# Streaming w_pq by quad of heads instead of by rows, in a conditioned decoder block on eight cores

## The diff under test

w_pq is laid out so that units 40 to 43 hold the columns of quad 0 (all 1024 rows, two blocks of 128 rows to a unit) and units 44 to 47 those of quad 1. The sub-keys leave the ring for a buffer of their own, loaded just ahead of w_pq, so the ring carries 52 units instead of 53. Query, transposition and scores are computed quad by quad, and VectorE starts on a quad when its scores are copied. The matmuls that spread h over the partitions stand ahead of w_pq instead of behind the scores. The bytes moved are the same.

```diff
--- before.py
+++ after.py
...
@@ -52,8 +52,8 @@
 ROW_MODS = (GT_M, SC_F, SH_F)
 STREAM = (("mod", SC_M), ("mod", SH_M), ("in", "qi"), ("in", "ka"), ("modT", GT_M), ("in", "qa"), ("in", "va"),
           ("in", "kr"), ("modT", SC_F), ("in", "qr"), ("in", "vr"), ("modT", SH_F), ("in", "gr"), ("out", 0), ("pq", 0),
-          ("keys", 0), ("mod", GT_F))
-UNITS_OF = {"mod": 4, "modT": 4, "in": 2, "out": 4, "pq": 8, "keys": 1}
+          ("pq", 1), ("mod", GT_F))
+UNITS_OF = {"mod": 4, "modT": 4, "in": 2, "out": 4, "pq": 4}
 FIRST_UNIT = {}
 
 USER = []
...
@@ -95,6 +95,7 @@
 
         ring = [sb(f"ring{s}", UNIT) for s in range(RING)]
         h = sb("h", KC, TE)
+        keys = sb("keys", 2 * PEER_H, NKEYS)
         keep = sb("keep", KEEP_W)
         tab = sb("tab", TAB_W)
         rows = sb("rows", DQ)
...
@@ -135,7 +136,7 @@
         va, vr = part(TC, 512), part(TC, 512)
         h_spread = part(D, again=True)
         u_prod = part(D)
-        qry, qryT, score = part(512), part(512), part(QUADS * 2, NKEYS)
+        qry, qryT, score = part(QUADS, 2 * P), part(QUADS, 2 * P), part(QUADS * 2, NKEYS)
         cand = [part(PTOP * PTOP) for _ in range(QUADS)]
         hit = [part(2 * PTOP * PTOP) for _ in range(QUADS)]
 
...
@@ -200,13 +201,15 @@
         VALUES = (2, 7)
         INDEX, ISC, LOGITS, PROBT, ATT = 7, 5, 5, 4, 3
         INNER, INNERT, GR, RET, RETT = 3, 4, 5, 6, 4
-        MIXED, SUMS, HFT, QRY, QRYT, SCORE = 5, 6, 4, 2, 7, 3
+        MIXED, SUMS, HFT, QRYT, SCORE = 5, 6, 4, 7, 3
+        QRY = (2, 6)
         SPREAD, EXPERTS = (0, 1), 5
 
 
         c_loaded, keep_loaded, x_loaded = sem("c_loaded"), sem("keep_loaded"), sem("x_loaded")
         rows_cleared, rows_loaded, cols_loaded = sem("rows_cleared"), sem("rows_loaded"), sem("cols_loaded")
         kiwi_loaded, tab_loaded, x_own_loaded = sem("kiwi_loaded"), sem("tab_loaded"), sem("x_own_loaded")
+        keys_loaded = sem("keys_loaded")
         slot_loaded = [sem(f"slot_loaded{s}") for s in range(RING)]
         gathered = [sem(f"gathered{s}") for s in range(RING)]
         u_gathered = [sem(f"u_gathered{i}") for i in range(N_SPLIT)]
...
@@ -284,6 +288,8 @@
                     sp.dma_start(tab[:], tables).then_inc(tab_loaded, 16)
                 if n == FIRST_UNIT["in", "va"]:
                     sp.dma_start(x_own[:], x_rows).then_inc(x_own_loaded, 16)
+                if n == FIRST_UNIT["pq", 0]:
+                    sp.dma_start(keys[:], keys_in).then_inc(keys_loaded, 16)
                 sp.dma_start(unit(n)[:], stream[n]).then_inc(slot_loaded[n % RING], 16)
             sp.wait_ge(out_ready, 1)
             sp.dma_start(out, wide_junk[:]).then_inc(stored, 16)
...
@@ -389,15 +395,17 @@
             e.activation(rs[:], rs[:], ACT.Sqrt).then_inc(x1_root, 1)
             e.wait_ge(hfT_ready, 1)
             copy(hfT[:], ps[:, HFT, 0:T].rearrange("p (i t) -> p i t", i=2), hfT_copied)
-            e.wait_ge(*made(("pq", 0)))
-            copy(qry, ps[:, QRY, :], qry_copied)
-            e.wait_ge(qryT_ready, 1)
-            copy(qryT, ps[:, QRYT, :], qryT_copied)
-            e.wait_ge(*made(("keys", 0)))
-            copy(score, ps[:, SCORE, :].rearrange("p (a n) -> p a n", a=2 * QUADS), score_copied)
             e.wait_ge(spread_ready, 1)
             copy(h_spread[:, 0:512], ps[:, SPREAD[0], :], spread_copied)
             copy(h_spread[:, 512:D], ps[:, SPREAD[1], :], spread_copied)
+            for q in range(QUADS):
+                e.wait_ge(*made(("pq", q)))
+                copy(qry[:, q, :], ps[:, QRY[q], 0:2 * P], qry_copied)
+                e.wait_ge(qryT_ready, q + 1)
+                copy(qryT[:, q, :], ps[:, QRYT, 2 * P * q:2 * P * q + 2 * P], qryT_copied)
+                e.wait_ge(scored, q + 1)
+                copy(score[:, 2 * q:2 * q + 2, :],
+                     ps[:, SCORE, 2 * NKEYS * q:2 * NKEYS * q + 2 * NKEYS].rearrange("p (w n) -> p w n", w=2), score_copied)
             for q in range(QUADS):
                 e.wait_ge(gate_low, q + 1)
                 e.activation(pick_gate[:, q, :], cval[:, q, :], ACT.Exp, bias=low[:, q:q + 1],
...
@@ -636,8 +644,8 @@
 
 
 
-            e.wait_ge(score_copied, 1)
             for q in range(QUADS):
+                e.wait_ge(score_copied, q + 1)
                 for w in range(2):
                     found = first8(val[:, 2 * q + w, :], idx[:, 2 * q + w, :], score[:, 2 * q + w, :])
                 named = 0
...
@@ -928,33 +936,37 @@
             last.then_inc(hfT_ready, 1)
 
 
-            e.wait_ge(hfT_copied, 1)
-            for k in range(KC):
-                n = FIRST_UNIT["pq", 0] + k
-                loaded(n)
-                for g in range(G):
-                    last = e.matmul(ps[quarter(g), QRY, :], hfT[:, k % 2, TO * (k // 2):TO * (k // 2) + TO],
-                                    unit(n)[:, 512 * g:512 * g + 512], start=(k == 0), stop=(k == KC - 1))
-                last.then_inc(units_used, 1)
-            e.wait_ge(qry_copied, 1)
-            for i in range(4):
-                last = turn(QRYT, P * i, qry[:, P * i:P * i + P])
-            last.then_inc(qryT_ready, 1)
-            n = FIRST_UNIT["keys", 0]
-            loaded(n)
-            e.wait_ge(qryT_copied, 1)
-            for i in range(4):
-                for g in range(G):
-                    half = 4 * g + i
-                    last = e.matmul(ps[quarter(g), SCORE, NKEYS * i:NKEYS * i + NKEYS], qryT[:, P * i + TO * g:P * i + TO * g + TO],
-                                    unit(n)[:, NKEYS * half:NKEYS * half + NKEYS], start=True, stop=True)
-            last.then_inc(units_used, 1)
-
-
             for dq in range(G):
                 last = e.matmul(ps[:, SPREAD[dq // 2], DQ * (dq % 2):DQ * (dq % 2) + DQ], spread_w[:, dq, :], hf[:],
                                 start=True, stop=True)
             last.then_inc(spread_ready, 1)
+
+
+            e.wait_ge(hfT_copied, 1)
+            for q in range(QUADS):
+                for k in range(KC):
+                    n = FIRST_UNIT["pq", q] + k // 2
+                    if k % 2 == 0:
+                        loaded(n)
+                    for g in range(G):
+                        first = D * (k % 2) + 2 * P * g
+                        last = e.matmul(ps[quarter(g), QRY[q], 0:2 * P], hfT[:, k % 2, TO * (k // 2):TO * (k // 2) + TO],
+                                        unit(n)[:, first:first + 2 * P], start=(k == 0), stop=(k == KC - 1))
+                    if k % 2:
+                        last.then_inc(units_used, 1)
+                e.wait_ge(qry_copied, q + 1)
+                for w in range(2):
+                    last = turn(QRYT, 2 * P * q + P * w, qry[:, q, P * w:P * w + P])
+                last.then_inc(qryT_ready, 1)
+                e.wait_ge(keys_loaded, 16)
+                e.wait_ge(qryT_copied, q + 1)
+                for w in range(2):
+                    for g in range(G):
+                        at = NKEYS * (2 * q + w)
+                        last = e.matmul(ps[quarter(g), SCORE, at:at + NKEYS],
+                                        qryT[:, q, P * w + TO * g:P * w + TO * g + TO], keys[:, 2 * (2 * g + q) + w, :],
+                                        start=True, stop=True)
+                last.then_inc(scored, 1)
             e.wait_ge(mod_copied, 4)
             modulation(GT_F)
 
...
@@ -1021,8 +1033,8 @@
     source.update({("modT", m): units(w_ada[0][:, m * D:m * D + D].T, 2) for m in ROW_MODS})
     source.update({("in", w): units(w_in[0][:, at[w]:at[w] + 512], 4) for w in W_IN})
     source["out", 0] = units(w_out[0], 2)
-    source["pq", 0] = units(w_pq[0], 1)
-    source["keys", 0] = sub_keys[0].reshape(2 * PEER_H, NKEYS, P).transpose(2, 0, 1).reshape(1, P, UNIT)
+    by_quad = w_pq[0].reshape(D, G, QUADS, 2 * P)
+    source.update({("pq", q): units(by_quad[:, :, q].reshape(D, D), 2) for q in range(QUADS)})
 
     kiwi_cols = list(range(at["ki"], at["ki"] + ATT_D)) + [at["wi"] + G * a + g for g in range(G) for a in range(QUADS)]
     xT = x[0].reshape(T, KC, P).transpose(2, 1, 0)
...
@@ -1031,6 +1043,7 @@
         "c_cols": columns(c[0]),
         "keep_in": keep,
         "stream": np.concatenate([source[part] for part in STREAM]),
+        "keys_in": sub_keys[0].reshape(2 * PEER_H, NKEYS, P).transpose(2, 0, 1),
         "rows_in": np.concatenate([b_ada[0], norm_ffn_g[0], norm_final_g]).reshape(N_ROWS, DQ),
         "cols_in": np.stack([columns(norm_mix_g[0])] + [columns(b_ada[0][m * D:m * D + D]) for m in ROW_MODS], axis=1),
         "kiwi_in": w_in[0][:, kiwi_cols].reshape(KC, P, KIWI).transpose(1, 0, 2),
```

More of the change, by code:

```diff
@@ L85, with build @@
 KIWI = ATT_D + ATT_H
-def build(nc, c_cols, keep_in, xT, stream, rows_in, cols_in, kiwi_in, tables, x_rows, experts, out):
+def build(nc, c_cols, keep_in, xT, stream, keys_in, rows_in, cols_in, kiwi_in, tables, x_rows, experts, out):
     with ExitStack() as ctx:
@@ L250, in build @@
                                                              sem("score_copied"))
```

(3 more changed lines are left out.)

## The computation

```python
def peer_ffn(h, w_pq, sub_keys, u_emb, v_emb):      # 8 heads, 128 sub-keys of 128, 16 picks, 16384 experts
    def block(xb):
        qry = (xb @ w_pq).reshape(t, PEER_HEADS, 2, PEER_HALF)
        sc = jnp.einsum('thpd,hpnd->thpn', qry, sub_keys)
        v1, i1 = lax.top_k(sc[:, :, 0], kk)          # kk = 16
        v2, i2 = lax.top_k(sc[:, :, 1], kk)
        cand = (v1[..., :, None] + v2[..., None, :]).reshape(t, PEER_HEADS, kk * kk)
        cid = (i1[..., :, None] * PEER_NKEYS + i2[..., None, :]).reshape(t, PEER_HEADS, kk * kk)
        top_s, pos = lax.top_k(cand, kk)
        eid = jnp.take_along_axis(cid, pos, axis=-1)
        gate = jax.nn.softmax(top_s, axis=-1)
        act = jax.nn.gelu(jnp.einsum('thkd,td->thk', u_emb[eid], xb), approximate=False)
        return jnp.einsum('thk,thkd->td', gate * act, v_emb[eid])

mod = jax.nn.silu(c) @ w_ada + b_ada                 # sh_m, sc_m, gt_m, sh_f, sc_f, gt_f
...
h = rmsnorm(x, norm_ffn_g) * (1 + sc_f) + sh_f
x = x + gt_f * peer_ffn(h, w_pq, sub_keys, u_emb, v_emb)
return rmsnorm(x, norm_final_g)
```

## Baseline

| | |
|---|---|
| time, median of 3 runs | 289.88 us (289.17 to 290.13) |
| the profiled execution, slowest core | 289.3 us span (cores: 284.7 to 289.3) |
| DMA | 91.82 MB, mean 317 GB/s |
| of it the queue of the stream | 57.72 MB |
| of it the queue of the gathers | 33.90 MB |
| TensorE matmuls | 170.6 us busy (59%) |
| VectorE | 135.8 us busy (47%) |
| GpSimd | 41.0 us busy (14%) |
| ScalarE | 36.9 us busy (13%) |
| chain that ended last | DMA 57%, PE 21%, DVE 9% |

### Its profile

How to read it: one execution, slowest core, us unless ns; L and a number is a source line. 1 busy time by engine, 2 the same in 40 slices (tenths; PEclk the granted TensorE clock), 3 DMA queues, 4 the chain that set the end, 5 groups by cost and what they waited for, 6 DMA issues and landing times.

```text
span 289.3 us, 3360 instructions; the slowest of 8 cores (284.7 to 289.3 us)
## 1 busy us (share of the span) xinstructions
PE 170.6 (59%) x1335; PEld 76.9 (27%) x1335; DVE 135.8 (47%) x349; ACT 36.9 (13%) x88; POOL 41.0 (14%) x44
## 2 busy tenths in 40 slices
PE   3494287994999999967375787007223322423433
PEld 3361146443643464443110062001000000000000
DVE  2033023089952986823300039997454445454642
ACT  2610030000104000132000023031000000000020
POOL 3000000000000000000000005757433234400000
PEclk9999859997799999997966559755555555555555
DMA  6999999999999999999999998999999999999960
GB/s 136 309 326 351 336 346 328 343 351 327 340 340 324 327 340 332 352 339 339 341 341 349 345 330 280 263 317 348 336 344 327 340 338 344 342 339 336 309 220 19
DMA packets 13838, 91.82 MB, mean 317 GB/s; under 512 B 1696, under 2 KB 2096, under 8 KB 3328
## 3 DMA queue, kind: packets, MB, share of 16 engines
q1 hardware_dynamic: 8496, 57.72, 59.7%
q0 software_dynamic: 5328, 33.90, 35.3%
HBM read 91.49 MB, written 0.13 MB: 317 GB/s over the span
## 4 chain that ended last, share of the span: by engine, by line
DMA 57%; PE 21%; DVE 9%; SPq 5%; POOL 3%; issue 3%; ACT 1%; POOLq 0%; DVEq 0%
DMA ring<-stream 33%; PE ps L759 14%; DMA ring<-experts,eid 13%; DMA ring<-experts,half_id 12%; SPq L287 4%; PE ps L767 1%; POOL ring L306 1%; PE ps L749 1%; PE ps L968 1%; POOL ring L315 1%; DVE shared L685 1%; DVE shared L608 1%; PE ps L839 1%; PE ps L936 1%; PE ps L949 1%
## 5 line engine op out<-in xcount | busy, mean ns | idle before, releaser
L968 PE MATMUL ps<-ring,lhs 128*32 128x256 f32 x256 | 34.6, 630 | 68.7 <-DVE lhs L676 62.1
L685 DVE CUSTOM_DVE_ANT_0 shared<-ring,shared 128x1024 f32<-128x1024 f32 x32 | 39.2, 1225 | 41.3 <-DMA ring<-experts,eid 37.3
L306 POOL DMA_INDIRECT ring<-experts,eid x28 | 29.9, 1067 | 199.5 <-PE ps L724 172.8
L759 PE MATMUL ps<-ring,h 128*128 128x512 f32 x128 | 56.2, 595 | 0.0
L968 PEld LDWEIGHTS ps<-ring,lhs 128*32 128x32 f32 x256 | 7.3, 140 | 95.7 <-issue 85.5
L759 PEld LDWEIGHTS ps<-ring,h 128*128 128x128 f32 x128 | 23.8, 190 | 28.4 <-issue 28.3
L481 DVE CUSTOM_DVE_ANT_0 ring<-ring,c_row 128x1024 f32<-128x1024 f32 x24 | 28.0, 1219 | 3.4 <-DMA ring<-stream 3.4
L724 PE MATMUL ps<-ring,c_col 128*32 128x256 f32 x192 | 13.1, 404 | 11.3 <-DMA ring<-stream 11.3
L936 PE MATMUL ps<-ring,hfT 128*32 128x512 f32 x64 | 14.2, 993 | 7.1 <-DMA ring<-stream 6.5
L410 ACT ACTIVATE gelus<-dots 128x1 f32<-128x1 f32 x32 | 6.5, 203 | 82.1 <-DVE dots L685 82.1
L322 ACT ACTIVATE shared<-ps 128x512 f32<-128x512 f32 x13 | 7.3, 596 | 69.9 <-PE ps L767 26.1
(11 more groups left out here) (186 smaller groups left out, 167.6 us busy)
## 6 DMA issues: line engine op xcount, KB each, us to landing
ring<-stream SPq DMA_DIRECT2D x53, 1024.0 KB, 32.3
h<-xT SPq DMA_DIRECT2D x1, 1152.0 KB, 9.2
tab<-tables SPq DMA_DIRECT2D x1, 544.0 KB, 30.5
ring<-experts,eid POOLq DMA_INDIRECT x28, 32.7
kiwi<-kiwi_in POOLq DMA_DIRECT2D x1, 288.0 KB, 10.7
keep<-keep_in SPq DMA_DIRECT2D x1, 139.0 KB, 3.3
x_own<-x_rows SPq DMA_DIRECT2D x1, 128.0 KB, 31.8
ring<-experts,half_id POOLq DMA_INDIRECT x8, 33.8
```

Of the source, the lines that this page charges most:

```text
L306: pool.indirect_dma_start(out=unit(n)[:], out_offset=None, in_=experts, in_offset=bass.IndirectOffsetOnAxis(ap=eid[:, j:j + 1], axis=0)).t ...
L685: e.tensor_tensor_reduce(u_prod, unit(n)[:, 0:D], h_spread, 1.0, 0.0, ALU.mult, ALU.add, dots[:, j:j + 1]).then_inc(dot_ready, 1)
L759: last = e.matmul(ps[:, banks[c], :], h[:, k, P * c:P * c + P], block_w, start=(k == 0), stop=(k == KC - 1))
L968: last = e.matmul(ps[quarter(dq), EXPERTS, 0:DQ], lhs[j % LHS_RING][:], unit(n)[:, first:first + DQ], start=(j == 0), stop=(j == N_GATHERS ...
```

## Forecast, written ahead of the run

The prediction took the kernel to be bound by its DMA engines almost throughout. Idle 1.1 us plus half of 2 us at low rate made 2.1 us off 289.9: 287.8, stated as 287.7 us, range 285.5 to 289.9.

## Timing with the edit

The edit saved 0.58% of the run time.

The changed kernel takes 288.49 us (median of 20 runs, 287.55 to 289.07) against 289.94 us (20 runs) before, so the medians are 1.45 us apart. The ratio worked out from all the runs is 0.9942, with a 95% interval of 0.9927 to 0.9956 (that of the medians is 0.9950): a gain of about half a per cent, clear of the noise. The profiled execution has a span of 286.4 us on its slowest core (cores 284.1 to 286.4; before 284.7 to 289.3). In these two executions the mean over the cores falls from 286.9 to 285.25 us.

A forecast was written before the change was run, and what follows sets the result against it.

The forecast's parts named there:

- the 11 us by which the first gather comes earlier: Handover from stream to gathers: first gather issued near 164.5 us instead of 175.34, 11 us earlier, no gain in itself.
- earlier names of the experts are worth nothing: Naming of the experts: coming earlier gains nothing in itself, as fourteen gathers are ahead of the engines either way.
- The idle time before the first gathers: From 175 to 180 us: engines only 78% busy, 1.1 us idle, which gathers queued beside the stream surely win back.
- The gain from the low rate of the busy engines: From 175 to 190 us: half of the other 2 us, spent busy at a low rate, comes back.
- the second quad is named 7 us earlier: Naming of the second quad's experts: some 7 us earlier than in the kernel before.
- sharing delays the stream's last units at no cost: Last units of w_pq and of the last modulation: their delay by sharing costs nothing, the queue being never empty.
- The rival, that a mix of stream and gathers runs slower: Some 20 us of shared engines at 295 GB/s instead of 340: costs 2.6 us, time 291.4 us; slower given 0.10.

## Review

### Why the prediction was right, and which of its terms was mis-sized

The main cause, shown: the kernel moves the same 91.8 MB through DMA engines that are busy almost all the time, and its time changes by what these engines lose at the handover from the weight stream to the gathers of expert rows. Before, they were idle there for 1.53 us on the mean of the cores (up to 2.85 on one core); after, for 0.30. The shortfall, which is the time lost against a rate of 340 GB/s between 160 and 210 us, fell by 1.64 us, and the median time by 1.45 us (ratio of all runs 0.9942). The cause was tested by closing and opening the hole without the rest of the change. With w_pq, the query weights, left by rows and only the first eight gathers let out early, on made-up row numbers, the time was 288.4 us, that of the changed kernel. With the changed kernel's gathers held back to the end of the stream, the shortfall was 6.89 us above that of the kernel before and the time 7.02 us longer.

The gain is one of the slowest core above all. Over all executions the slowest core's span fell from 288.3 to 286.6 us, the mean core's only from 285.9 to 285.3. In the profiled execution before, the hole was 0.25 us on one core and 2.85 on another, and the five cores with 1.45 us or more had the longest spans (287.4 to 289.3, the others 284.7 to 285.5). The one profiled execution before was longer than usual, so the shortfall and the time agree to about 1 us and not, as the numbers seem to say, to 0.2.

- **That the 11 us by which the first gather comes earlier are no gain in themselves: right.** The first gather went out at 164.24 us on the slowest core (164.5 was forecast) and at 162.5 on the mean of the cores, 12 us earlier than before. With the first gather of the changed kernel held back by another 6 us (to 168.5 us on the mean of the cores), behind the last use of w_pq, the kernel took 288.41 us, against 288.49 without the wait.
- **That earlier names of the experts are worth nothing: right, and tested both ways.** The kernel before, with only its first eight gathers given row numbers made from x so that they could be issued at about 165 us, took 288.4 us, although the experts of its second quad (the second half of the heads) were named at 192.7 us on the mean of the cores, against 193.4 before. The changed kernel with its gathers held back to the end of the stream took 297.1 us, although its second quad was named at 180.3 us.
- **The idle time before the first gathers, put at 1.1 us: about right, with some luck.** It was read on one core, at a DMA share of 0.78 from 175 to 180 us. On the mean of the cores the idle time fell by 1.23 us. The cores differ by a factor of ten, and that the one chosen was near the mean is luck; the shares of all cores should have been read.
- **The gain from the low rate of the busy engines, put at 1.0 us: mis-sized.** I took half of some 2 us that a rate of 252 to 295 GB/s from 180 to 190 us seemed to cost. Over all cores, busy but slow engines cost 1.02 us before and 0.61 after, so the term measured 0.4. The forecast of 2.1 us in all was 1.64 in the traces and 1.45 in the time. One core's GB/s from 180 to 185 us said too much: that core moved 252 GB/s while two others moved 374. That half of it would come back was a guess, and two fifths did.
- **That the second quad is named 7 us earlier: roughly right, and without effect.** It was 9.5 us on the mean of the cores (183.9 against 193.4), 2.8 us between the two cores profiled as slowest. On four of the eight cores a late copy on ScalarE, 171.6 to 176.0 us instead of about 168, put the names off by some 7 us; why it was late is open. With the gathers held behind w_pq the copy was not late, the second quad was named at 180.9 us, 3 us earlier still, and the time did not move.
- **That sharing delays the stream's last units at no cost: right, as far as it was seen.** The last modulation's last unit reached TensorE at 191.48 us on the slowest core, 12 us later than on the slowest core before, and the kernel was faster all the same.
- **The rival, that a mix of stream and gathers runs slower, at 295 GB/s, and costs 2.6 us: it happened only in a small part.** From 165 to 190 us the slowest core moved 321 to 351 GB/s. On the mean of the cores the rate was 331, 322 and 320 GB/s in the three stretches of 5 us from 170 us on, which costs 0.7 us against 340; that is most of what is left of the shortfall (0.91 us) after the change.

What I had not seen is a cost within the change. Its side parts alone (sub-keys in their own buffer ahead of w_pq, the matmuls that spread h ahead of w_pq, w_pq still by rows) took 293.42 us, 1.0122 of the kernel before: 1 MB more ahead of w_pq delays the last unit of w_pq and with it the first gather (both by 3.06 us on core 2), and the hole is 3.2 us wider on the mean of the cores. The streaming by quad pays this back and the gain besides.

How the 16 DMA engines are shared is seen on the slowest core of the changed kernel from 175 to 180 us (the queues by name, with packets, MB and share of the 16 engines):

```profile
q0 software_dynamic: 108, 0.84, 53.1%
q1 hardware_dynamic: 106, 0.77, 47.1%
```

Gathers (q0) and stream (q1) take nearly half each. The Trainium skill, page "DMA: Bandwidth & Descriptors", section "Queues, rings and completion order", says that each DMA engine takes turns between the queues that have work, a packet at a time; 108 against 106 packets in these 5 us agree with equal turns.

### What to carry to other kernels

Where the DMA engines are the limit, look for the stretches in which they run dry, on every core and not only on the slowest, and price a change by the idle time it closes, not by how much earlier something is ready. The metric here is the slowest core, and a hole that differs from core to core costs it more than it costs the mean. At a handover from one kind of transfer to another, have some of the second kind queued before the first ends: a first gather at 168.5 us was as good as one at 162.5, where the stream alone, with all gathers held back, began to run out at about 174 us. Everything that stands in the stream ahead of the data on which the next transfers depend delays these transfers, by about its own length (3 us for 1 MB here), so what can come behind them should.

### What the runs showed of the hardware that I had not expected

- The stream ends raggedly. In the changed kernel with its gathers held back to the end of the stream, nothing is queued behind it. There the mean share of the 16 DMA engines on core 2 was 0.98 from 172 to 174 us and then 0.51, 0.12 and 0.06 in stretches of 2 us, and the last unit reached TensorE at 180.77 us, over 6 us after the fall began. So a hole opens well before the last unit is used. Why the end is ragged was not tried.
- The first gather takes time to move rows. In the same kernel GpSimd began it at 183.02 us on core 2, and the DMA engines were still until 185 (in the two stretches: busy times of the engines, granted clock, DMA share, GB/s):

```profile
183.02 1.01 POOL L314 DMA_INDIRECT ring<-experts,eid  x1 [179.90 <-PE ps L734]
```

```profile
184.00:185.00 1.00, 0.00 (x0) 0.00 (x0) 0.00 (x0) 0.01 (x1) 0.69 (x2) 1.00 0.00 0
185.00:186.00 1.00, 0.00 (x0) 0.00 (x0) 0.00 (x0) 0.00 (x0) 0.70 (x2) 1.00 0.40 57
```

On core 5 it was begun at 179.75 us and the engines stood still until 181. Read in steps of 0.25 us, the first rows moved 1.5 to 1.75 us after GpSimd's start on all four cores with odd numbers and 2.5 to 3.25 us after it on the four with even numbers; why was not tried. The Trainium skill, page "DMA: Bandwidth & Descriptors", section "Latency and other measured facts", gives about 1 us to the first byte of a transfer issued by GpSimd; here it was more, counted from the start of GpSimd's instruction.
- After a hole the gathers run below the usual rate at a full DMA share: 267 GB/s at 0.97 from 185 to 190 us on core 0 of the kernel with the side parts alone, and 277 GB/s on the mean of its cores. Some cores run above it while others are idle in part: from 180 to 185 us of the same kernel one core moved 380 GB/s at 0.99, while two others stood at shares of 0.73 and 0.86. What the cores share there was not tried.
